# Moving the row products and row sums of the adaLN modulation to a later tile step in the attention loop of a DiT block

## The chip, the cores and the metric

One core of a Trainium2 chip runs the whole block as one program. The metric is the device time of one execution in microseconds (us), median of several runs. Engines are named as in the profile: PE is TensorE (PEld its weight loads), ACT is ScalarE, DVE is VectorE, POOL is GpSimd, and SP is the queue that issues the DMAs. Each engine works through its own list of instructions in order and waits at semaphores for the others.

## The reference

Two layers over 1024 latent tokens of width 1024: layer 0 mixes tokens by multi-head latent attention (8 heads, 256 context tokens as extra keys), layer 1 by a short gated convolution. Each is followed by a SwiGLU network. Every sub-layer is modulated by vectors that a linear map of the condition gives (adaLN):

```python
sh1, sc1, g1, sh2, sc2, g2 = jnp.split((silu_c @ ada_w[i] + ada_b[i])[:, None, :], 6, axis=-1)
...
h = modulate(rmsnorm(x, norm_mix[i]), sh1, sc1)
y, y_c = mla_mixer(h, h_c, ...)          # scores, softmax, values, w_o
x = x + g1 * y
x = x + g2 * swiglu(modulate(rmsnorm(x, norm_ffn[i]), sh2, sc2), ffn_w_gate[i], ffn_w_up[i], ffn_w_down[i])
```

The product `silu_c @ ada_w` is one vector times a matrix of 1024 by 6144 for each layer. The change is about where a part of this small product is done while attention runs.

## The kernel before, in words

Attention works in groups. A group is one head and one half (512) of the queries; there are 16, four (`gb` 0 to 3) in each pass of a loop, three passes in the loop and a fourth written out behind it. Every float32 matrix product is done as three products of rounded halves (`mm3`, lines 482 to 484 in the trace: hi by hi, lo by hi, hi by lo). A group goes over ten key tiles `k`. At each k PE transposes a tile of the softmax output (item T, L866), ACT copies it from PSUM rounded (`pt_hi`, L1216), DVE takes the rest (`pt_lo`, L1530), and two steps later PE multiplies it with the values (item PV). Between them PE computes scores of the next group (S, L800 to L805), DVE takes their maximum (M, L1765), and ACT the exponential (X, L1253). `group_script` writes the order of all these items once, and every engine walks through that same list, doing only its own part.

The odd groups also prepare the queries of a coming head: at k = 4 item W, at k = 5 and 6 items R0 and R1, at k = 7 and 8 items Q0 and Q1. For an R item PE projects, ACT copies the result to `qsb` (L1212), DVE shuffles it to `qsh` (L1691), and POOL rotates it by position with two products and a sum (`rotate`, L2124, L2125, L2128), 128x512 each.

T, OH, B, W, R and Q share two PSUM banks in turn, a ring: PE may begin an entry when the entry two before it has been read by ACT, and for T, W and Q by DVE too.

Into this order the modulation is woven. Of `ada_w`, 32 rows of outputs (128 each, held as 128x1024) are handled in attention, two for each group. SP loads a row into one of two buffers (`mod_in`, L571), POOL multiplies it by SiLU(c) (`mod_product`, L2153, semaphore `mod_p` when done), and ACT sums the products along the free axis in place (L1276, semaphore `mod_c` when done). There is a single product buffer, `mod_prod`, so product and sum alternate strictly. POOL places a product at the PV items of `MOD_AT`, ACT a sum at the PV items of `MOD_SUM_AT`. POOL waits for no PV item; these entries only set where the product stands among POOL's rotations.

In the last pass there are no query items. Instead ACT and DVE round the tiles of `w_o` (`w_hi`, `wo_lo`) and the heads' outputs (`o_hi`, `o_lo`) there, at the places of the table `PREP`, and in the last group PE multiplies the two (`out_part`, L845 to L847).

Of the kernel before, what the change touches and what calls it, by code (L numbers as in the profile page):

```python
# [94 lines left out]
SPLIT_KINDS = {"T", "W", "Q"}  # L95
QUERY_STAGE = (("W", 0), ("R", 0), ("R", 1), ("Q", 0), ("Q", 1))
NORM_AT = {4: 0, 8: 1, 12: 2}
MOD_AT = {1: 0, 3: 1}
MOD_SUM_AT = {3: 0, 5: 1}
PARTS_AT = {6: (0,), 7: (1,), 8: (2,), 9: (3,), 0: (4,), 1: (5, 6), 2: (7,), 3: (8,), 4: (9, 10), 5: (11,)}  # L100
EXP_AT = {9: 0, 2: 1, 4: 2, 6: 3}
EARLY_PARTS = 4
# [2 lines left out]
def group_script(gb, last):  # L105

    out = []

    def scores(k):
        group = gb + 2 if k >= 6 else gb + 1
        if last and group > 3:
            return
        for n in PARTS_AT[k]:
            out.append(("S", group, n))
            if n % 3 == 2:  # L120
                out.append(("M", group, n // 3))

    for k in range(KT):
        if k > 0:
            out.append(("PV", gb, k))
        group, at = (gb, k + 2) if k + 2 < KT else (gb + 1, k + 2 - KT)
        if not (last and group > 3):
            out.append(("T", group, at))
        if k in EXP_AT:
            group = gb + 2 if k == 9 else gb + 1  # L130
            if not (last and group > 3):
                out.append(("X", group, EXP_AT[k]))
        scores(k)
        if k == 0:
            out.append(("PV", gb, 0))
        if k == 1:
            out.append(("OH", gb, 0))
        if k == 3:
            out.append(("B", gb, 0))
        if k == 8 and not (last and gb == 3):  # L140
            out.append(("V", gb + 1, 0))
        if gb % 2 == 1 and not last:
            if k == 1:
                out.append(("HW", gb, 0))
            if 4 <= k <= 8:
                kind, half = QUERY_STAGE[k - 4]
                out.append((kind, gb, half))
        if gb % 2 == 0 and not (last and gb == 2):
            if k == 3:
                out.append(("UV", gb, 0))  # L150
            if k in (0, 4):
                out.append(("F", gb, k // 4))
    return out
# [142 lines left out]
def build(nc, x_t, ctx_t, cc, c_row, ada_pe, ada_rows, vec, consts, rope, head_w, stream, out_t):  # L296
# [790 lines left out]
    def _(act):  # L1087
# [53 lines left out]
        def ada_row_out(group, bank):  # L1141

            act.wait_ge(ada_mm, 2 * group + 2)
            copy(ada_row[:, 0:HT], ps[:, bank, :]).then_inc(ada_row_a, 1)
# [87 lines left out]
        def prepare(what, n, half=None):  # L1232

            if what == "wo":
                top("out", 0, "wo", n, (q_ready, HEADS))
            else:
                split_head(n, half)
# [19 lines left out]
        def item(kind, gb, k, group_n=0):  # L1257

            if kind == "X":
                exp_tile(gb, k)  # L1260
            elif kind in RING_KINDS:
                ring_out(kind, k, gb, head_parity(gb), group_n)
            elif kind == "HW":
                head_hi()
            elif kind == "UV":
                value_hi(head_parity(gb))

        def group(gb, last_pass, group_n):
            for kind, turn, k in group_script(gb, last_pass):
                item(kind, turn, k, group_n)  # L1270
                if kind == "PV":
                    if k in MOD_SUM_AT:
                        n = 2 * gb + MOD_SUM_AT[k]
                        C.add("mod_p")
                        act.wait_ge(mod_p, C.at("mod_p"))
                        nc.scalar.activation(mod_prod[:], mod_prod[:], ACT.Copy, accum_out=mod_new[:, n:n + 1])\  # L1276
                            .then_inc(mod_c, 1)
                        C.add("mod_c")
                    if last_pass and (gb, k) in PREP:
                        prepare(*PREP[gb, k])  # L1280
# [16 lines left out]
        for b in range(3):  # L1297
            n = min(4, KT - 4 * b)
# [11 lines left out]
        with act.Fori(0, passes) as i:  # L1310
            C.enter(i, {"rg": RING_PASS, "mx": 16, "in_head": 32, "q_ready": 2, "pv": 40,
                        "mod_p": 8, "mod_c": 8, "mod_out": 1})
            for gb in range(4):
                group(gb, False, i * 4 + gb)
            mods_to_place(i)
            C.leave(passes)
        for gb in range(4):
            group(gb, True, 4 * passes + gb)
# [787 lines left out]
    def _(pool):  # L2106
# [35 lines left out]
        def rotate_queries(k):  # L2142
            C.add("q_sh")
            pool.wait_ge(q_sh, C.at("q_sh"))
            rotate(qsb[k][:], qsh[k][:], k, q_rot)

        def mod_product(k, first):
            C.add(f"in_mod{k}", 16)
            pool.wait_ge(in_mod[k], C.at(f"in_mod{k}"))
            if not first:  # L2150
                pool.wait_ge(mod_c, C.at("mod_c"))
            C.add("mod_c")
            nc.gpsimd.tensor_tensor(mod_prod[:], mod_raw[:, k, :], row_a[:], ALU.mult).then_inc(mod_p, 1)  # L2153

        def group(gb, last_pass):
            for kind, _, k in group_script(gb, last_pass):
                if kind == "R":
                    rotate_queries(k)
                if kind == "PV" and k in MOD_AT:
                    mod_product(MOD_AT[k], False)  # L2160

# [113 lines left out]
```

## Time and profile before

| | |
|---|---|
| median of 3 runs | 2549.69 us (2548.94 to 2551.09) |
| the profiled execution, its own time | 2549.69 us |
| its span in the trace | 2548.3 us |
| PE busy | 2456.2 us, 96% of the span |
| DVE, ACT, POOL busy | 49%, 28%, 15% |
| chain that ended last, by engine | PE 87%, DVE 7%, ACT 2% |

Times in the trace count from the start of the span. Attention's loop and its last pass lie from about 168 to 640 us; the first network, the convolution and the second network follow. A busy PE is the sum of its matmuls as the profile models their ends. A row of the timeline has in brackets how long the engine was idle before the instruction and which instruction released it.

### The profile page before, as it was taken

What the parts mean: (1) busy time and instruction counts of PE and PEld (TensorE: products, weight loads), DVE (VectorE), ACT (ScalarE), POOL (GpSimd) and SP (SyncE); (2) the same over time, 40 slices, a digit from 0 to 9 for tenths busy, and PEclk for the clock granted to TensorE, in tenths of its full rate; (3) what the DMA queues carried; (4) which work ended last, traced back from release to release, by engine and by line L of the source; (5) the groups of instructions that cost most, each with busy time, mean ns of one, the idle gap of its engine ahead of it and who ended that gap; (6) DMA issues with size and microseconds to landing.
All of it is one profiled execution on the core that took longest, in us unless ns stands there. A gap on an engine that the chain in (4) does not pass through costs nothing.

```text
span 2548.3 us, 28635 instructions
## 1 busy us (share of the span) xinstructions
PE 2456.2 (96%) x11405; PEld 2020.8 (79%) x11405; DVE 1257.2 (49%) x1840; ACT 706.7 (28%) x1090; POOL 369.7 (15%) x215
## 2 busy tenths in 40 slices
PE   6889999999989999999999999999999999999998
PEld 4677788877878888888888788888788888888886
DVE  7556666666574433333333663454733333333334
ACT  5245555554332222222211421111411111111112
POOL 4222232321231111111110300001200000000002
PEclk9889999999999999999999999999999999999999
DMA  7001111122222222222221211121011111111111
GB/s 274 32 23 48 39 39 47 39 75 91 75 91 91 91 91 83 81 86 85 89 75 50 66 42 42 50 67 33 25 43 48 50 50 50 50 50 50 50 33 66
DMA packets 48047, 163.30 MB, mean 64 GB/s; under 512 B 5184, under 2 KB 6592, under 8 KB 47808
## 3 DMA queue, kind: packets, MB, share of 16 engines
q1 hardware_dynamic: 47936, 161.72, 19.0%
q8 instruction: 81, 1.33, 0.2%
q14 instruction: 30, 0.25, 0.0%
HBM read 157.51 MB, written 4.19 MB: 63 GB/s over the span
## 4 chain that ended last, share of the span: by engine, by line
PE 87%; DVE 7%; ACT 2%; issue 1%; DMA 1%; POOL 1%; SPq 0%; DVEq 0%; ACTq 0%; POOLq 0%
PE ps L482 25%; PE ps L484 25%; PE ps L483 25%; PE ps L866 2%; PE ps L800 1%; PE ps L804 1%; PE ps L801 1%; PE ps L802 1%; PE ps L805 1%; DVE h_lo L1871 1%; PE ps L845 1%; DVE mx_raw L1765 1%; PE ps L847 1%; PE ps L846 1%; DVE tmp L1864 1%
## 5 line engine op out<-in xcount | busy, mean ns | idle before, releaser
L482 PE MATMUL ps<-h_hi,w_hi 128*128 128x512 f32 x1792 | 701.2, 391 | 15.1 <-DVE h_lo L1871 15.1
L483 PE MATMUL ps<-h_lo,w_hi 128*128 128x512 f32 x1792 | 698.6, 390 | 0.0
L484 PE MATMUL ps<-h_hi,w_lo 128*128 128x512 f32 x1792 | 698.5, 390 | 0.0
L1891 DVE TENSOR_TENSOR ab<-ab,ps 128x512 f32<-128x512 f32 x88 | 60.5, 687 | 735.6 <-PE ps L484 715.9
L482 PEld LDWEIGHTS ps<-h_hi,w_hi 128*128 128x128 f32 x1792 | 337.1, 188 | 90.0 <-DVE h_lo L1871 20.6
L484 PEld LDWEIGHTS ps<-h_hi,w_lo 128*128 128x128 f32 x1792 | 337.3, 188 | 70.5
L483 PEld LDWEIGHTS ps<-h_lo,w_hi 128*128 128x128 f32 x1792 | 337.3, 188 | 69.3
L1719 DVE SCALAR_TENSOR_TENSOR x<-ps,mods,x 128x512 f32<-128x512 f32 x448 | 325.5, 748 | 104.5 <-PE ps L484 85.8
L482 PE MATMUL ps<-g_hi,w_hi 128*128 128x512 f32 x832 | 325.7, 392 | 3.7 <-DVE x L1719 2.9
L484 PE MATMUL ps<-g_hi,w_lo 128*128 128x512 f32 x832 | 324.4, 390 | 0.0
L483 PE MATMUL ps<-g_lo,w_hi 128*128 128x512 f32 x832 | 324.3, 390 | 0.0
L1340 ACT ACTIVATE ab<-ps 128x512 f32<-128x512 f32 x88 | 52.6, 597 | 912.3 <-PE ps L484 912.3
L2113 POOL TENSOR_TENSOR acc<-acc,sq 128x512 f32<-128x512 f32 (+1 forms) x66 | 91.8, 1392 | 1245.0 <-ACT sq L1102 1241.4
L1122 ACT CAST w_hi<-raw 128x1024 fp32r<-128x1024 f32 x172 | 173.6, 1051 | 288.9 <-PE ps L484 245.5
L1530 DVE TENSOR_TENSOR w_lo<-raw,w_hi 128x1024 fp32r<-128x1024 f32 x168 | 203.1, 1224 | 20.9 <-ACT w_hi L1122 20.8
L482 PEld LDWEIGHTS ps<-g_hi,w_hi 128*128 128x128 f32 x832 | 156.4, 188 | 39.6 <-DVE x L1719 4.9
L2188 POOL TENSOR_TENSOR mod_raw_f<-mod_raw_f,row_f 128x1024 f32<-128x1024 f32 x48 | 115.1, 2409 | 491.3 <-DMA mod_raw_f<-ada_rows 491.0
L484 PEld LDWEIGHTS ps<-g_hi,w_lo 128*128 128x128 f32 x832 | 156.6, 188 | 32.8
L483 PEld LDWEIGHTS ps<-g_lo,w_hi 128*128 128x128 f32 x832 | 156.6, 188 | 32.2
L1530 DVE TENSOR_TENSOR pt_lo<-ps,pt_hi 128x512 fp32r<-128x512 f32 x160 | 108.8, 688 | 118.3 <-ACT pt_hi L1216 118.3
L1216 ACT CAST pt_hi<-ps 128x512 fp32r<-128x512 f32 x160 | 93.6, 585 | 130.7 <-PE ps L866 130.4
L2153 POOL TENSOR_TENSOR mod_prod<-mod_raw,row_a 128x1024 f32<-128x1024 f32 x32 | 76.6, 2393 | 276.1 <-ACT mod_prod L1276 242.9
(259 smaller groups left out, 2800.4 us busy)
## 6 DMA issues: line engine op xcount, KB each, us to landing
raw<-stream SPq DMA_DIRECT2D x172, 512.0 KB, 3.6
mod_raw_f<-ada_rows SPq DMA_DIRECT2D x48, 512.0 KB, 4.5
mod_raw<-ada_rows SPq DMA_DIRECT2D x32, 512.0 KB, 3.6
ada_ring<-ada_pe SPq DMA_DIRECT2D x16, 512.0 KB, 12.5
x<-x_t SPq DMA_DIRECT2D x8, 512.0 KB, 7.2
out_t<-x SPq DMA_DIRECT2D x16, 256.0 KB, 2.0
hraw<-head_w SPq DMA_DIRECT2D x8, 384.0 KB, 3.1
x0a<-x_t SPq DMA_DIRECT2D x2, 1024.0 KB, 6.7
```

Of the source, the lines that this page charges most:

```text
L482: nc.tensor.matmul(out, w[0][wi], a[0][ai], start=start, stop=False)
L483: nc.tensor.matmul(out, w[0][wi], a[1][ai], start=False, stop=False)
L484: return nc.tensor.matmul(out, w[1][wi], a[0][ai], start=False, stop=stop)
L1122: copy(dst, raw[k][:]).then_inc(t_hi, 1)
L1216: copy(pt_hi[:, (10 * gb + k) % 4, :], ps[:, bank, :]).then_inc(ra, 1)
L1340: nc.scalar.activation(ab[unit % 2][:], ps[:, 2 * (unit % 2), :], ACT.Silu).then_inc(sil, 1)
L1530: return nc.vector.tensor_tensor(dst, full, hi.bitcast(F32), ALU.subtract)
L1719: nc.vector.scalar_tensor_tensor(out=x[:, m, HALF[half]], in0=ps[:, out_bank(d, m), :], scalar=mods[:, gate + m:gate + m + 1], in1=x[:, m, ...
L1891: nc.vector.tensor_tensor(ab[unit % 2][:], ab[unit % 2][:], ps[:, 2 * (unit % 2) + 1, :], ALU.mult)\
L2113: nc.gpsimd.tensor_tensor(acc_of(j)[:, 0:cols], acc_of(j)[:, 0:cols], sq[C.n["sqa"] % 2][:, 0:cols], ALU.add).then_inc(sqa, 1)
L2153: nc.gpsimd.tensor_tensor(mod_prod[:], mod_raw[:, k, :], row_a[:], ALU.mult).then_inc(mod_p, 1)
L2188: nc.gpsimd.tensor_tensor(mod_raw_f[n % 2][:], mod_raw_f[n % 2][:], row_f[:], ALU.mult).then_inc(modf_p, 1)
```

## The change

The product and the sum now have one table. A group's two products stand on POOL's list at the PV items of k = 5 and k = 7 (before: 1 and 3), and its two sums on ACT's list at the same two places (before: 3 and 5). Nothing is added or removed.

```diff
-MOD_AT = {1: 0, 3: 1}
-MOD_SUM_AT = {3: 0, 5: 1}
+MOD_AT = {5: 0, 7: 1}
...
                 if kind == "PV":
-                    if k in MOD_SUM_AT:
-                        n = 2 * gb + MOD_SUM_AT[k]
+                    if k in MOD_AT:
+                        n = 2 * gb + MOD_AT[k]
                         C.add("mod_p")
                         act.wait_ge(mod_p, C.at("mod_p"))
```

The lists of PE, DVE and SP are the same as before. First, POOL's list in an odd group of the loop, before: the two products (`mod_prod`), then the two rotations (`qsb_128` is R0, `qsb_129` is R1). Line numbers of the changed kernel are one lower.

```order
L2151 REGISTER_ALU [waits s_in_mod0]
L2153 TENSOR_TENSOR mod_prod<-mod_raw,row_a 128x1024 [waits s_mod_c]
L2151 REGISTER_ALU [waits s_in_mod1]
L2153 TENSOR_TENSOR mod_prod<-mod_raw,row_a 128x1024 [waits s_mod_c]
L2144 ISA
L2124 TENSOR_TENSOR qsb_128<-qsb_128,tab 128x512 [waits s_in_tab,s_q_sh]
L2125 TENSOR_TENSOR qsh_130<-qsh_130,tab 128x512
L2127 REGISTER_ALU
L2128 TENSOR_TENSOR qsb_128<-qsb_128,qsh_130 128x512 [waits s_gp]
L2144 REGISTER_ALU
L2124 TENSOR_TENSOR qsb_129<-qsb_129,tab 128x512 [waits s_in_tab,s_q_sh]
```

The same place of POOL's list with the change:

```order
L2152 TENSOR_TENSOR mod_prod<-mod_raw,row_a 128x1024 [waits s_mod_c]
L2143 ISA
L2123 TENSOR_TENSOR qsb_128<-qsb_128,tab 128x512 [waits s_in_tab,s_q_sh]
L2124 TENSOR_TENSOR qsh_130<-qsh_130,tab 128x512
L2126 REGISTER_ALU
L2127 TENSOR_TENSOR qsb_128<-qsb_128,qsh_130 128x512 [waits s_gp]
L2143 REGISTER_ALU
L2123 TENSOR_TENSOR qsb_129<-qsb_129,tab 128x512 [waits s_in_tab,s_q_sh]
L2124 TENSOR_TENSOR qsh_131<-qsh_131,tab 128x512
L2126 REGISTER_ALU
L2127 TENSOR_TENSOR qsb_129<-qsb_129,qsh_131 128x512 [waits s_gp]
L2150 REGISTER_ALU [waits s_in_mod1]
```

The second product of an odd group has moved behind both rotations; the first still stands ahead of them.

Second, ACT's list in the same odd group around k = 6 and 7, before: the last exponential, the copy of R1, then the copies of tile 9 and of Q0.

```order
L1253 ACTIVATE pbuf,rsum<-ps,nmax 128x1280 [waits s_mx]
L1202 REGISTER_ALU
L1212 COPY qsb_129<-ps 128x512 [waits s_rg]
L1202 REGISTER_ALU
L1215 REGISTER_ALU [waits s_rg]
L1216 CAST pt_hi<-ps 128x512 [waits s_pv]
```

With the change:

```order
L1252 ACTIVATE pbuf,rsum<-ps,nmax 128x1280 [waits s_mx]
L1201 REGISTER_ALU
L1211 COPY qsb_129<-ps 128x512 [waits s_rg]
L1274 REGISTER_ALU
L1275 ACTIVATE mod_prod,mod_new<-mod_prod 128x1024 [waits s_mod_p]
L1201 REGISTER_ALU
```

The group's second sum now stands between the copy of R1 and the copy of tile 9.

Third, ACT's list in the second group (`gb` 1) of the last pass, before, from k = 2 to k = 8 (`raw_110` is the second tile of `w_o`):

```order
L1253 ACTIVATE pbuf,rsum<-ps,nmax 128x1280 [waits s_mx]
L1276 ACTIVATE mod_prod,mod_new<-mod_prod 128x1024 [waits s_mod_p]
L1122 CAST w_hi<-raw_110 128x1024 [waits s_q_ready,s_in_raw1]
L1216 CAST pt_hi<-ps 128x512 [waits s_pv,s_rg]
L1218 COPY inv_rows<-ps 128x512 [waits s_rg]
```

With the change, first the same place and then k = 6 to 8 of the group:

```order
L1252 ACTIVATE pbuf,rsum<-ps,nmax 128x1280 [waits s_mx]
L1121 CAST w_hi<-raw_110 128x1024 [waits s_q_ready,s_in_raw1]
L1215 CAST pt_hi<-ps 128x512 [waits s_pv,s_rg]
L1217 COPY inv_rows<-ps 128x512 [waits s_rg]
...
L1252 ACTIVATE pbuf,rsum<-ps,nmax 128x1280 [waits s_mx]
L1275 ACTIVATE mod_prod,mod_new<-mod_prod 128x1024 [waits s_mod_p]
L1215 CAST pt_hi<-ps 128x512 [waits s_pv,s_rg]
L1229 CAST o_hi0a<-o 128x512
```

The sum has left the place ahead of the rounding of `w_o` and now stands ahead of tile 9, with a rounding of a head's output (`o_hi`, and `o_lo` on DVE) behind it. The third group of the last pass has the same order at k = 6 to 8.

## Rows read from the trace of the kernel before

**Rows 1.** The page, part 4: the chain that ended last.
```profile
PE 87%; DVE 7%; ACT 2%; issue 1%; DMA 1%; POOL 1%; SPq 0%; DVEq 0%; ACTq 0%; POOLq 0%
```

**Rows 2.** Waits on DVE's pt_lo, 168 to 516 us: total us, times, longest.
```profile
PE ps L866 <- DVE pt_lo L1530: 0.3, 1, 0.3
```

**Rows 3.** Same stretch, PE's weight loads.
```profile
PEld ps L866 <- DVE pt_lo L1530: 3.3, 13, 0.6
```

**Rows 4.** Who waited for L1276 (us, times).
```profile
  POOL mod_prod L2153: 242.9, 19
```

**Rows 5.** Timeline of POOL in an odd group: start, us, idle before and releaser.
```profile
273.85 1.29 POOL L2124 TENSOR_TENSOR qsb<-qsb,tab 128x512 f32<-128x512 f32 x1 [7.53 <-DVE qsh L1691]
...
280.34 1.29 POOL L2128 TENSOR_TENSOR qsb<-qsb,qsh 128x512 f32<-128x512 f32 x1
281.59 2.39 POOL L2153 TENSOR_TENSOR mod_prod<-mod_raw,row_a 128x1024 f32<-128x1024 f32 x1
```

**Rows 6.** Timeline of ACT in the same odd group.
```profile
262.69 1.07 ACT L1276 ACTIVATE mod_prod<-mod_prod 128x1024 f32<-128x1024 f32 x1
...
263.73 0.59 ACT L1216 CAST pt_hi<-ps 128x512 fp32r<-128x512 f32 x1
...
275.56 0.59 ACT L1212 COPY qsb<-ps 128x512 f32<-128x512 f32 x1 [0.56 <-PE ps L484]
276.75 0.58 ACT L1216 CAST pt_hi<-ps 128x512 fp32r<-128x512 f32 x1 [0.60 <-PE ps L866]
```

**Rows 7.** Timeline of DVE there, its work on tile 9.
```profile
277.37 0.69 DVE L1530 TENSOR_TENSOR pt_lo<-ps,pt_hi 128x512 fp32r<-128x512 f32 x1 [0.28 <-ACT pt_hi L1216]
```

**Rows 8.** Timeline of PE there.
```profile
279.69 0.60 PE L866 MATMUL ps<-ident,pbuf 128*128 128x128 f32 x4
...
284.15 0.39 PE L805 MATMUL ps<-kr_lo,qr 128*128 128x512 f32 x1
285.31 0.66 PE L866 MATMUL ps<-ident,pbuf 128*128 128x128 f32 x4 [0.77 <-DVE qa_lo L1530]
```

**Rows 9.** Timeline of PE in the first network's start.
```profile
709.02 0.50 PE L482 MATMUL ps<-h_hi,w_hi 128*128 128x512 f32 x1 [1.72 <-DVE h_lo L1871]
...
714.56 0.80 PE L482 MATMUL ps<-h_hi,w_hi 128*128 128x512 f32 x1 [3.88 <-DVE h_lo L1871]
```

**Rows 10.** Busy us by engine, granted clock, DMA in the stretch behind it.
```profile
714.60:717.80 3.20, 3.20 (x10) 2.62 (x10) 2.89 (x4) 2.47 (x3) 0.00 (x0) 0.50 0.00 0
```

**Rows 11.** Timeline of the last pass, groups 0 and 1.
```profile
546.02 1.22 DVE L1530 TENSOR_TENSOR wo_lo<-raw,w_hi 128x1024 fp32r<-128x1024 f32 x1
...
552.34 1.06 ACT L1276 ACTIVATE mod_prod<-mod_prod 128x1024 f32<-128x1024 f32 x1
...
553.63 2.37 POOL L2153 TENSOR_TENSOR mod_prod<-mod_raw,row_a 128x1024 f32<-128x1024 f32 x1 [18.31 <-ACT mod_prod L1276]
...
554.45 2.63 DVE L1530 TENSOR_TENSOR wo_lo<-raw,w_hi 128x1024 fp32r<-128x1024 f32 x1 [2.60 <-ACT w_hi L1122]
...
557.00 0.68 DVE L1530 TENSOR_TENSOR pt_lo<-ps,pt_hi 128x512 fp32r<-128x512 f32 x1
...
557.73 1.12 PE L866 MATMUL ps<-ident,pbuf 128*128 128x128 f32 x4 [2.75 <-DVE pt_lo L1530]
```

**Rows 12.** Timeline of group 1 of the last pass, k = 7 and 8.
```profile
567.59 0.58 ACT L1216 CAST pt_hi<-ps 128x512 fp32r<-128x512 f32 x1
...
568.81 0.68 DVE L1530 TENSOR_TENSOR o_lo<-o,o_hi0a 128x512 fp32r<-128x512 f32 x1
570.28 0.69 DVE L1530 TENSOR_TENSOR pt_lo<-ps,pt_hi 128x512 fp32r<-128x512 f32 x1 [0.79 <-ACT pt_hi L1216]
```

**Rows 13.** The same place in group 2 of the last pass.
```profile
593.55 0.58 ACT L1216 CAST pt_hi<-ps 128x512 fp32r<-128x512 f32 x1
...
595.66 0.68 DVE L1530 TENSOR_TENSOR pt_lo<-ps,pt_hi 128x512 fp32r<-128x512 f32 x1
...
599.13 0.50 PE L482 MATMUL ps<-pt_hi,tok_hi 128*128 128x512 f32 x1 [2.07 <-DVE olat L1787]
```

## The prediction, made before the run

> **What bounds the kernel now.** I read the chain that ended last first. PE carries 87% of it [rows 1], and all of the changed instructions lie in attention, where the edit can matter only if it makes PE wait or stops it from waiting. So I read next the waits of PE between 168 and 516 us, the twelve groups of the loop. The reader is to see that PE loses almost nothing on `pt_lo` for its transposes: one wait of 0.3 us [rows 2]. Then who waits for the sum L1276: POOL only, 242.9 us in 19 waits [rows 4]. ACT never waited for a product in this stretch, since each product was done long before its sum came up. So the sums' waits are free now. What is not free by itself is the order on POOL, and for that I read the timeline of one odd group, 262 to 286 us.
>
> **The odd groups of the loop (six of them).** In the trace the two rotations run back to back on POOL from 273.85 us; the last instruction of the second starts at 280.34 and the next instruction, a product, at 281.59 and takes 2.39 [rows 5]. There this is the first product of the next group, which nobody needs for long. With the change the second product of this same group stands at that place. It has its row and a free buffer by then (the first sum is done at k = 5), so it takes the same time: done at 281.59 + 2.39 = 283.98.
>
> ACT comes to the matching sum much sooner. The copy of R1 starts at 275.56 and that of tile 9 at 276.75 [rows 6]; the sum stands between them, so ACT waits from about 276.1 to 284.0, some 7.9 us. The wait can't be met earlier: R1 on POOL needs the copy ACT has just made, so rotation and product, most of 8 us, always come after that copy. The sum costs 1.04 from its start to that of the copy behind it (262.69 to 263.73) [rows 6]. Tile 9 is thus copied at 283.98 + 0.05 + 1.04 = 285.07 instead of 276.75. The 0.05 is what lies between the end of `pt_lo` (557.00 + 0.68) and PE's start at 557.73 [rows 11]; I take it for any release.
>
> Queued behind the sum on ACT are tile 9, Q0, tile 10, Q1 and the next exponential. DVE waits for tile 9 first, and everything of DVE's stands behind that. PE has work ahead of it: tile 9's transpose is done, then come one part of scores, Q0 and PV 8. But the next transpose (tile 0 of the next group) takes the ring bank of tile 9, which must have been read by ACT and DVE. DVE starts 0.62 after ACT (276.75 to 277.37) [rows 6, 7], and PE 0.73 after DVE (557.00 to 557.73) [rows 11]: 285.07 + 0.62 + 0.73 = 286.42. In the trace that transpose starts at 279.69 [rows 8]. So PE stands still for 286.42 - 279.69 = 6.7 us, six times: **40.2 us**.
>
> Then the clock. PE waited 1.72 us before 709.02, and its matmuls kept their length; after a wait of 3.88 us at 714.56 they took longer, and for the 3.2 us behind it the granted clock reads 0.50, the lower level of 1.2 GHz [rows 9, 10]. In the last pass a wait of 2.75 us has the same consequence: the transposes at 557.73 take 1.12 [rows 11] where they take 0.60 at 279.69 [rows 8]. A wait of 6.7 us should do so each time. Some 3.2 us at half speed lose 1.6 us of work. At the end of each odd group PE has slack, though: the matmul at 284.15 leaves 0.23 later and the next starts at 285.31 [rows 8], some 0.9 us. The net is 0.7 each, **4.2 us**. From both sides: 0, if the clock stays up or the slack takes all, and 6 x 1.6 = 9.6 more, if the low stretch lasts twice as long.
>
> **The sums at k = 3 that go.** They delay the copy behind them by 1.04 in sixteen groups. The weight loads of PE waited 3.3 us in 13 places for this kind of release [rows 3], but the matmuls only 0.3 [rows 2]; the load runs ahead of the matmul, and an early load gains nothing. I take 0.03 for each of 14, **-0.4 us**, between 0 and -3.3. The page Perfetto Trace Analysis of the Trainium skill, section Identifying the Most-Contended Engine, would have the headroom of TensorE judged by the busy share of the weight loads and not by that of the matmuls; by that the term would be -3.3. Here the starts of the matmuls decide, since the chain runs through them.
>
> In the even groups the second sum now stands ahead of tile 9. The ring there holds no Q0, so tile 9 has two more entries of time; I take nothing.
>
> **The last pass.** There are no rotations there, so no sum waits long. Three places change.
> - Group 1, k = 3. Before, the chain of PE's wait of 2.75 us at 557.73 is: sum at 552.34, rounding of `w_o` on ACT, `wo_lo` on DVE from 554.45 for 2.63, `pt_lo` at 557.00 [rows 11]. The same `wo_lo` took 1.22 at 546.02 [rows 11]. The difference of 1.41 lies beside a product on POOL, 553.63 to 556.00. Sum and product are both gone from here: 1.04 + 1.41 = 2.45 of the wait of 2.75 goes, and with it, since the rest is far below 1.72, the low clock behind it, 1.6: **-4.0 us**. Between -2.4 and -4.4.
> - Group 1, k = 7. The sum now starts at 567.59, where tile 9 is copied, and the product 1.29 later (552.34 to 553.63 [rows 11]): 568.88 to 571.27. DVE's `o_lo`, before at 568.81 for 0.68, comes after tile 9, so at 569.9, into that product. By `wo_lo` it then ends about 0.6 behind the product's end, 571.8; `pt_lo` at 570.28 waits for nothing of that now [rows 12] and would start 1.6 later, on the path to the next scores: **+1.6 us**, between 0 and 2.4.
> - Group 2, k = 7. The same, but there PE has no scores left to hide anything: the sum's 1.04 delays tile 9 (593.55), and `o_lo` falls into the product, so `pt_lo` (595.66) comes 2.1 to 2.4 later, and with it PE's start at 599.13, for which it waited 2.07 [rows 13]: **+2.4 us**. The wait grows above the 2.75 that already brought the low clock: **+1.6 us** more, or 0.
>
> The rule behind the last two has its words in SBUF — State Buffer of the Trainium skill, section Who interferes with whom: a VectorE instruction with two inputs in SBUF contends with a GpSimd instruction that reads SBUF, and the later one waits in full. The trace agrees: 2.63 against 1.22 for the same `wo_lo` [rows 11]. Without it the sum would be some 3 us less at the two places of k = 7.
>
> SP's loads of x and of `w_o` follow the last rows of the modulation in its queue, so they start some 2 us later. Their first use is a group later; I take nothing.
>
> **The sum.** 40.2 + 4.2 - 0.4 - 4.0 + 1.6 + 2.4 + 1.6 = 45.6 us, on the profiled execution's own 2549.69 (span 2548.3 and 1.4 around it), which is also the median. So 2595.3, say **2595 us**, 1.8% slower.
>
> **The rivals.**
> - PE takes up part of the stall. If the slack of 0.9 us at each odd group's end goes against the stall and the clock does not fall, each costs 6.7 - 0.9 = 5.8, six times 34.8, and with all of -3.3 and the last pass at +1.6 this gives 2583. For it: there is such slack. Against it: the slack is itself the length of a chain through ACT and DVE that starts at the transpose and so moves with it.
> - The low clock lasts longer or the delayed chain adds waits: twice the low stretch for each stall, 6 x 1.6 = 9.6 more, 2605.
> - Faster: the product is there when ACT arrives. If POOL had the second product done by 276.1, no stall would exist, and what remains are the k = 3 gains and, if `o_lo` does not meet the products, nothing against them: -0.4 - 4.0 = 2545. It decides at 7.9 us of earliness on POOL. For it: sums never waited before [rows 4]. Against it: POOL's list has both rotations ahead of the product, and they start at 273.85 only.
> - No difference: the table sets nothing that PE feels, because PE works ahead by more than I count, or the gain and the stall cancel. It would need 8 us of work ahead; the ring leaves it 3.
>
> **How the numbers follow.** The forecast has 0.70, the smaller stall 0.13, the longer clock 0.12, faster 0.03, no difference 0.02. The range goes from the smaller stall to just short of the longer clock, 2582 to 2604. A run of this kernel tells 0.2%, about 5 us, from no change. Slower 0.95, within 0.02, faster 0.03.
>
> **What the profile would show.** In the list of waits a new one, ACT's `mod_prod` for POOL's, six times nearly 8 us, 47 us in all; PE waiting for DVE's `pt_lo` six times, near 6.5 us each; POOL's wait for the sum much shorter in odd groups; granted clock 0.50 for some 3 us behind each. In the last pass no wait of 2.75 us in group 1 and a longer one at the end of group 2. The time from one odd group to the next should grow by about 7.4 us. I am wrong if ACT waits much less than 7 us at k = 7, if PE's wait is clearly shorter than ACT's less 1.2, or if the first network starts less than 35 us later.

## The result and the profile after

The changed kernel took 2593.31 us in the median of four runs (2588.33 to 2593.55), the kernel before 2549.47 us beside it in four (2548.94 to 2551.09). The ratio is 1.0166, 95% interval 1.0153 to 1.0178: 1.7% slower. Forecast were 2595 us and a range of 2582 to 2604. The profiled execution of the changed kernel took 2593.51 us, its span is 2592.2. Against the profiled execution before (2549.69) that is +43.8 us, where the sum of the prediction said +45.6. Line numbers of the changed kernel are one lower.

The page of the changed kernel, its parts 1, 4 and 5: busy times, the chain that ended last, and the transposes of attention (busy, mean ns | PE's idle time ahead of them).

```profile
PE 2466.7 (95%) x11405; PEld 2032.7 (78%) x11405; DVE 1256.1 (48%) x1840; ACT 705.3 (27%) x1090; POOL 369.3 (14%) x215
...
PE 75%; issue 12%; DVE 5%; POOL 3%; DMA 2%; ACT 2%; SPq 0%; POOLq 0%; ACTq 0%; DVEq 0%
...
L865 PE MATMUL ps<-ident,pbuf 128*128 128x128 f32 x640 | 100.1, 280 | 39.8 <-DVE pt_lo L1529 39.8
```

The busy time of PE rose by 10.5 us with the same work in the same 11405 matmuls, and 39.8 us of waiting stand ahead of the transposes. The chain, which ran 87% through PE before [rows 1], now shows 75% and a new share "issue" of 12%. That share is not used here: the waits and the starts on each engine explain the time without it.

The waits of the changed kernel in attention, 168 to 570 us (total us, times, longest):

```profile
...
DVE pt_lo L1529 <- ACT pt_hi L1215: 139.4, 79, 8.5
...
ACT mod_prod L1275 <- POOL mod_prod L2152: 46.7, 6, 7.8
...
PE ps L865 <- DVE pt_lo L1529: 39.2, 7, 6.5
...
PE ps L481 <- DVE pt_lo L1529: 4.9, 6, 0.8
```

The second line (ACT's sum waits for POOL's product) did not exist before: no sum waited for its product then. The third (PE's transposes wait for `pt_lo`) was 0.3 us in one wait [rows 2]. The wait passes from ACT (7.8 us) by way of DVE (8.5) to PE (6.5), six times. In rows of the timeline, in the odd group that answers to [rows 5 to 8]:

```profile
282.35 0.59 ACT L1211 COPY qsb<-ps 128x512 f32<-128x512 f32 x1 [0.57 <-PE ps L483]
...
287.12 1.26 POOL L2127 TENSOR_TENSOR qsb<-qsb,qsh 128x512 f32<-128x512 f32 x1
288.34 2.34 POOL L2152 TENSOR_TENSOR mod_prod<-mod_raw,row_a 128x1024 f32<-128x1024 f32 x1
290.71 1.06 ACT L1275 ACTIVATE mod_prod<-mod_prod 128x1024 f32<-128x1024 f32 x1 [7.77 <-POOL mod_prod L2152]
291.76 0.56 ACT L1215 CAST pt_hi<-ps 128x512 fp32r<-128x512 f32 x1
292.36 0.69 DVE L1529 TENSOR_TENSOR pt_lo<-ps,pt_hi 128x512 fp32r<-128x512 f32 x1 [8.51 <-ACT pt_hi L1215]
293.11 1.12 PE L865 MATMUL ps<-ident,pbuf 128*128 128x128 f32 x4 [6.47 <-DVE pt_lo L1529]
```

The first row is ACT's copy of R1. It ends at 282.94. ACT's next instruction is the sum, and all that ACT has to do behind it waits with it, until POOL has rotated R1 (last instruction at 287.12) and made the product behind it (288.34 to 290.68). The sum starts at 290.71. Tile 9 is copied at 291.76, DVE has its rest at 292.36, and only then may PE transpose the first tile of the next group, at 293.11. Those four transposes take 1.12 us where they took 0.60 [rows 8].

That longer duration is the clock. Windows of the changed kernel around this wait (length; busy us and count of PE, PEld, DVE, ACT, POOL; granted clock; DMA share, GB/s):

```profile
291.00:293.00 2.00, 0.00 (x0) 0.00 (x0) 0.64 (x2) 1.81 (x4) 1.07 (x1) 0.50 0.50 123
293.00:297.00 4.00, 3.89 (x14) 3.51 (x15) 2.70 (x4) 0.58 (x1) 1.28 (x1) 0.50 0.17 70
...
299.00:301.00 2.00, 2.00 (x12) 1.64 (x12) 1.93 (x5) 2.00 (x5) 0.00 (x0) 1.00 0.00 0
```

The clock reads 0.50 (1.2 GHz) already inside the wait, where it costs nothing, and for some 4 us of work behind it: the low stretch lasts from 290.3 to 297.2.

In the last pass the timeline of the changed kernel shows at the places of [rows 11 to 13]:

```profile
595.68 1.23 DVE L1529 TENSOR_TENSOR wo_lo<-raw,w_hi 128x1024 fp32r<-128x1024 f32 x1 [1.57 <-ACT w_hi L1121]
597.56 0.66 PE L865 MATMUL ps<-ident,pbuf 128*128 128x128 f32 x4 [0.32 <-DVE pt_lo L1529]
...
607.21 2.40 POOL L2152 TENSOR_TENSOR mod_prod<-mod_raw,row_a 128x1024 f32<-128x1024 f32 x1 [3.07 <-ACT mod_prod L1275]
608.18 1.97 DVE L1529 TENSOR_TENSOR o_lo<-o,o_hi0a 128x512 fp32r<-128x512 f32 x1
...
635.58 1.94 DVE L1529 TENSOR_TENSOR o_lo<-o,o_hi0a 128x512 fp32r<-128x512 f32 x1
635.72 0.79 PE L481 MATMUL ps<-pt_hi,tok_hi 128*128 128x512 f32 x1 [1.09 <-DVE pt_lo L1529]
...
641.20 0.79 PE L481 MATMUL ps<-pt_hi,tok_hi 128*128 128x512 f32 x1 [1.61 <-DVE olat L1786]
```

The wait of 2.75 us in group 1 has become 0.32 with `wo_lo` back at 1.23 us, and `o_lo`, 0.68 before [rows 12], takes 1.97 and 1.94 at the two places of k = 7, where the products now lie. Here the low clock began at 635.1, inside PE's wait of 1.09 us ahead of the matmul at 635.72, and lasted until 645.3.

**Where the 43.8 us are.** Three instructions of PE stand in the same order in both kernels and cut the span: the transpose with which attention's loop begins, the transposed sums of the first group of the last pass, and the first network's matmul behind the wait of 3.88 us [rows 9]. Here are the three of the changed kernel:

```profile
168.65 0.66 PE L865 MATMUL ps<-ident,pbuf 128*128 128x128 f32 x4 [0.34 <-DVE pt_lo L1529]
...
569.49 1.05 PE L887 MATMUL ps<-inv_diag,ones 128*128 128x128 f32 x8
...
758.15 0.79 PE L481 MATMUL ps<-h_hi,w_hi 128*128 128x512 f32 x1 [3.87 <-DVE h_lo L1870]
```

and of the kernel before (the third stands in [rows 9], at 714.56):

```profile
169.62 0.66 PE L866 MATMUL ps<-ident,pbuf 128*128 128x128 f32 x4 [0.34 <-DVE pt_lo L1530]
...
527.25 1.06 PE L888 MATMUL ps<-inv_diag,ones 128*128 128x128 f32 x8
```

Differences of such rows give the table below, for the profiled execution of each kernel (the experiments are those of the next section; the last column takes the spans as the profiles give them, to 0.1 us):

| kernel | attention starts at | loop | last pass, to the network | rest of the span |
|---|---|---|---|---|
| before | 169.62 | 357.63 | 187.31 | 1833.7 |
| changed | 168.65 | 400.84 | 188.66 | 1834.1 |
| products early, sums late | 169.38 | 357.39 | 189.80 | 1833.3 |
| loop alone | 170.17 | 400.89 | 188.60 | 1833.1 |
| last pass alone | 170.63 | 357.68 | 188.23 | 1835.0 |
| product between the rotations | 170.79 | 376.48 | 189.10 | 1834.1 |
| last pass spread | 169.22 | 357.73 | 184.71 | 1834.6 |
| small products, order of before | 167.05 | 357.19 | 185.86 | 1833.5 |
| small products, changed order | 170.63 | 400.83 | 186.00 | 1833.8 |

The change lies in the second and third of these times: +43.2 us in the loop and +1.35 in the last pass. Attention started 1.0 us earlier, and the rest took 0.3 longer; together +43.9, the difference of the spans. The start of attention scatters from 167.05 to 170.79 us over nine executions, although nothing ahead of it was changed. It goes with the clock ahead of it: the granted clock from 0 to 166 us averages 0.92 in the execution that starts at 167.05, 0.89 in the five that start from 168.65 to 170.17, and 0.88 in the three from 170.63 to 170.79. A difference of one or two us is therefore better read in the table than in the medians.

### The profile page after: what moved, and what is told of

The parts are those of the page before. It is cut to its first block, busy times and chain, and to the rows that moved or that the text cites. A ratio compares the mean times of both kernels' runs of the same rounds, so it can differ in the third digit from the quotient of the medians.

```text
span 2592.2 us, 28635 instructions
## 1 busy us (share of the span) xinstructions
PE 2466.7 (95%) x11405; PEld 2032.7 (78%) x11405; DVE 1256.1 (48%) x1840; ACT 705.3 (27%) x1090; POOL 369.3 (14%) x215
## 3 DMA queue, kind: packets, MB, share of 16 engines
q1 hardware_dynamic: 47936, 161.72, 18.9%
## 4 chain that ended last, share of the span: by engine, by line
PE 75%; issue 12%; DVE 5%; POOL 3%; DMA 2%; ACT 2%; SPq 0%; POOLq 0%; ACTq 0%; DVEq 0%
PE ps L481 23%; PE ps L482 23%; PE ps L483 23%; DVE h_lo L1870 1%; POOL mod_prod L2152 1%; PE ps L844 1%; PE ps L846 1%; PE ps L845 1%; DVE tmp L1863 1%; DMA mod_raw<-ada_rows 1%; DVE x L1718 1%; POOL qsb L2123 1%; POOL qsh L2124 1%; PE ps L865 1%; DMA ada_ring<-ada_pe 1%
## 5 line engine op out<-in xcount | busy, mean ns | idle before, releaser
L481 PEld LDWEIGHTS ps<-g_hi,w_hi 128*128 128x128 f32 x832 | 156.6, 188 | 39.8 <-DVE x L1718 5.0
L865 PE MATMUL ps<-ident,pbuf 128*128 128x128 f32 x640 | 100.1, 280 | 39.8 <-DVE pt_lo L1529 39.8
L865 PEld LDWEIGHTS ps<-ident,pbuf 128*128 128x128 f32 x640 | 81.2, 144 | 63.9 <-DVE pt_lo L1529 43.8
```

What stands on the lines that cost most here:

```text
L481: nc.tensor.matmul(out, w[0][wi], a[0][ai], start=start, stop=False)
L865: last = nc.tensor.transpose(ps[:, bank, j * P:(j + 1) * P], pbuf[:, 4 * (gb % 2) + j, k * P:(k + 1) * P], ident[:])
```

## The experiments

The medians of the kernel before beside them were 2549.86 us (2544.31 to 2552.02, 19 runs) for the first four variants and 2549.9 us (2547.1 to 2552.59, 21 runs) for the other three.

**Products early, sums late.** The loop's cost is put down to the product's place behind both rotations. Here the products keep their old place ahead of them, and only the sums take the new one:

```diff
 MOD_AT = {1: 0, 3: 1}
-MOD_SUM_AT = {3: 0, 5: 1}
+MOD_SUM_AT = {5: 0, 7: 1}
```

> The products stand where they stood before the change (k = 1 and 3, ahead of the rotations), the sums where the change puts them (k = 5 and 7). If the stall comes from the second product standing behind both rotations on POOL, it is gone in all six odd groups: ACT waits for no product, PE for no pt_lo of tile 9, and only the last pass's +1.4 us (read from the two traces) is left: about 2551 us. Rival, that the sums' new place on ACT (k = 7, ahead of tile 9) costs PE the time whatever POOL does: then each odd group still loses some us, 2570 us or more.

Measured: 2551.06 us (10 runs), ratio 1.0006 (0.9996 to 1.0015). In its list of waits, 168 to 570 us, ACT waits for no product, and PE's waits on DVE are these:

```profile
...
PE ps L482 <- DVE pt_lo L1530: 5.7, 7, 0.8
...
PE ps L866 <- DVE qa_lo L1530: 4.8, 6, 0.9
...
PE ps L866 <- DVE pt_lo L1530: 0.7, 2, 0.3
```

So a sum ahead of tile 9 costs nothing in the loop that can be measured when its product is there. The loop takes 357.39 us, against 357.63. This run shows that the late sums alone do not bring the loop's loss: it comes only with the product behind the rotations.

Its last pass took 2.5 us more than before, where +1.4 was expected. Some 1.4 of that belong to a second low stretch of the clock: from 573.02 to the wait for `olat` at 599.86 it takes 26.84 us, and the variant with the last pass alone, with the same order there and the clock up, 25.44 (574.54 to 599.98). The low clock began at 572.6, inside a PE wait of 0.82 us that follows one of 1.37.

**The two parts of attention apart.** The tables were split by pass: the new places in the loop alone, then in the last pass alone.

```diff
-MOD_AT = {1: 0, 3: 1}
-MOD_SUM_AT = {3: 0, 5: 1}
+MOD_AT = ({5: 0, 7: 1}, {1: 0, 3: 1})
+MOD_SUM_AT = ({5: 0, 7: 1}, {3: 0, 5: 1})
...
```

The first table of a pair holds for the loop, the second for the last pass. This is the loop alone; for the last pass alone the two tables of each pair change places.

> The changed tables in the loop's three passes, the former ones in the last pass. If the growth is 7.26 us for each of six odd groups (from the start of one product to that of the next pass's in both traces), 43.5 us: about 2593 us less 1.4, so 2592 us. Rival, that the last pass carries more of the growth: below 2588 us.

> The former tables in the loop, the changed ones in the last pass alone. From the marks of PE in both traces: group 1 gains 2.45, group 2 loses 2.28 and then 1.6 to the low clock: +1.4 us, 2550.9 us. Rival, that the last pass is a gain by itself (the wait of 2.75 us at k = 3 gone, nothing lost to the collisions): -4.0 us, 2545.5 us.

Measured: loop alone 2593.41 us (4 runs), ratio 1.0172 (1.0155 to 1.0189); last pass alone 2551.05 us (10 runs), 1.0007 (0.9998 to 1.0017). The waits with the loop's part alone:

```profile
...
ACT mod_prod L1276 <- POOL mod_prod L2153: 46.7, 6, 7.8
...
PE ps L866 <- DVE pt_lo L1530: 39.3, 7, 6.5
```

They are those of the full change, and so is the time of the loop (400.89 us). With the last pass alone the loop keeps its 357.68. In the last pass gain and loss nearly cancel: +0.9 us there, where the prediction's four terms add up to +1.6. The loop's variant shows how far the clock alone moves this part: its last pass has the old order and still took 1.3 us more than before. PE's wait of 2.75 us is there, and the low clock too, a little later: the transposes still took 0.66 us (1.12 in the kernel before), and the clock fell at 602.5, 0.9 us behind their start. First their row, then the windows ahead of the low stretch and at its end (it lasts from 602.5 to 605.9):

```profile
601.54 0.66 PE L866 MATMUL ps<-ident,pbuf 128*128 128x128 f32 x4 [2.75 <-DVE pt_lo L1530]
```

```profile
600.00:602.00 2.00, 0.46 (x5) 0.46 (x5) 2.00 (x3) 0.00 (x0) 0.00 (x0) 1.00 0.47 102
...
604.00:606.00 2.00, 2.00 (x6) 1.54 (x6) 0.00 (x0) 1.56 (x4) 0.30 (x1) 0.53 0.64 260
```

It fell a second time at 643.4, behind the wait of 2.07 us for `olat` that left it up in the kernel before, and 1.2 us were lost from there to the network (116.65 us against 115.43).

**The product between the rotations.** If ACT waits for what POOL has ahead of the product, one rotation fewer must shorten the wait by a rotation. The second product goes behind R0 and ahead of R1, with the sums as in the change:

```diff
-MOD_AT = {1: 0, 3: 1}
-MOD_SUM_AT = {3: 0, 5: 1}
+MOD_AT = {5: 0, 6: 1}
+MOD_SUM_AT = {5: 0, 7: 1}
```

> The second product of a group stands on POOL at k = 6, behind the rotation R0 and ahead of R1; the sums are at k = 5 and 7. If POOL's order sets the stall, the product is done one rotation (3.87 us) earlier: ACT waits 3.9 us instead of 7.8 and PE 2.6 instead of 6.5. With the low clock behind it as before (0.7 net) 6 x 3.3 = 20 us and the last pass's 1.4: 2571 us. If the clock stays up at the shorter wait, 2567 us. Rival, that the stall does not scale with the product's lateness (ACT waits as long for another reason): 2590 us or more.

Measured: 2572.29 us (4 runs), ratio 1.0088 (1.0071 to 1.0105), half of the loss; the loop takes 376.48 us, 18.9 more than before. First its waits in the same stretch, then its timeline in the odd group, with the same transposes of the next one:

```profile
...
ACT mod_prod L1276 <- POOL mod_prod L2153: 24.2, 6, 4.1
...
PE ps L866 <- DVE pt_lo L1530: 16.7, 7, 2.8
```

```profile
281.50 2.39 POOL L2153 TENSOR_TENSOR mod_prod<-mod_raw,row_a 128x1024 f32<-128x1024 f32 x1
283.92 1.06 ACT L1276 ACTIVATE mod_prod<-mod_prod 128x1024 f32<-128x1024 f32 x1 [4.01 <-POOL mod_prod L2153]
...
286.32 1.11 PE L866 MATMUL ps<-ident,pbuf 128*128 128x128 f32 x4 [2.72 <-DVE pt_lo L1530]
...
348.79 0.66 PE L866 MATMUL ps<-ident,pbuf 128*128 128x128 f32 x4 [2.74 <-DVE pt_lo L1530]
```

ACT's wait falls from 7.8 to 4.1 us and PE's from 6.5 to 2.8, by 3.7 each: the rotation of R1, three instructions of some 1.3 us [rows 5]. Two waits of the same length in the same program had different consequences, though: behind 2.72 us the transposes took 1.12, behind 2.74 us 0.66. The windows behind the two waits:

```profile
287.00:292.00 5.00, 5.00 (x17) 4.16 (x16) 3.49 (x9) 1.18 (x2) 3.03 (x2) 0.50 0.02 7
349.00:355.00 6.00, 5.60 (x33) 4.57 (x32) 5.05 (x12) 3.22 (x6) 3.53 (x2) 1.00 0.06 25
```

The clock fell behind three of the six waits, and stayed at 1.00 behind the other three. So the length of a wait near 2.7 us does not settle by itself whether the clock falls.

**Only the gain of the last pass.** The order of the loop is that of before. In the last pass the sums leave the places ahead of the `w_o` roundings that PE's wait of 2.75 us came from, and those at k = 7 go to other places; the products follow by their single buffer:

```diff
+LAST_SUM_AT = {(0, 3): 0, (0, 5): 1, (1, 5): 2, (2, 3): 3, (2, 5): 4, (3, 1): 5, (3, 3): 6, (3, 5): 7}
...
```

> The loop as before the change. In the last pass the eight sums stand at (group, k) = (0,3) (0,5) (1,5) (2,3) (2,5) (3,1) (3,3) (3,5): none ahead of the rounding of w_o in group 1, none at k = 7, and the spare one in the last group, where PE is busy without a gap. Theory: the wait of 2.75 us and the low clock behind it go (-4.0) and no o_lo that matters meets a product: 2545.5 us. Rival, that the gain in group 1 is given back elsewhere (at group 1's end, as in the changed kernel): 2549.5 us.

Measured: 2547.72 us (2544.13 to 2549.22, 11 runs), ratio 0.9991 (0.9982 to 1.0000), at the edge of what can be told from no change, and less than the 4.0 us expected. Its timeline at the place of [rows 11] and at that of [rows 13]:

```profile
553.08 1.23 DVE L1531 TENSOR_TENSOR wo_lo<-raw,w_hi 128x1024 fp32r<-128x1024 f32 x1 [1.56 <-ACT w_hi L1123]
554.96 0.66 PE L867 MATMUL ps<-ident,pbuf 128*128 128x128 f32 x4 [0.32 <-DVE pt_lo L1531]
...
594.62 2.36 POOL L2154 TENSOR_TENSOR mod_prod<-mod_raw,row_a 128x1024 f32<-128x1024 f32 x1 [7.15 <-ACT mod_prod L1277]
594.86 2.40 DVE L1790 CAST olat_hi<-olat 128x512 fp32r<-128x512 f32 x1
594.88 0.80 PE L483 MATMUL ps<-pt_hi,tok_hi 128*128 128x512 f32 x1 [2.07 <-DVE olat L1788]
```

The window behind the last of them:

```profile
595.00:597.50 2.50, 2.50 (x6) 2.02 (x7) 2.47 (x2) 0.00 (x0) 1.98 (x1) 0.50 1.03 418
```

The wait of 2.75 us is down to 0.32. The last pass takes 184.71 us, 2.6 less than before. By its rows, 2.5 of it were gained up to these transposes (527.25 to 557.73 before, 526.95 to 554.96 here), where the prediction's term without its clock says 2.45, and 1.5 from there to the wait of 2.07 us (41.40 to 39.92), for the low clock behind 557.73 is gone. But behind the wait of 2.07 us, which left the clock up in the kernel before (the matmul at 599.13 took 0.50 [rows 13]), the clock fell here (0.80), and 1.35 were lost again on the way to the network. The window of the kernel before behind the same wait:

```profile
599.80:602.30 2.50, 2.50 (x13) 2.02 (x12) 1.66 (x3) 0.00 (x0) 0.00 (x0) 1.00 1.04 416
```

A product does meet work of DVE here: the cast `olat_hi`, 0.43 us in the kernel before (at 599.11), takes 2.40. It does not reach PE: the part from the wait for `olat` to the network takes 116.78 us here and 116.81 in the changed order with small products, where the clock falls too and no such product lies.

**Products of the last pass cut to 8 columns.** This takes the length away from the products that VectorE's roundings lie beside, and leaves their place. The sums are the same, so 8 of the 32 modulation values are not computed rightly. First in the kernel before, then in the changed one:

```diff
-            nc.gpsimd.tensor_tensor(mod_prod[:], mod_raw[:, k, :], row_a[:], ALU.mult).then_inc(mod_p, 1)
+            nc.gpsimd.tensor_tensor(mod_prod[:, 0:cols], mod_raw[:, k, 0:cols], row_a[:, 0:cols], ALU.mult).then_inc(mod_p, 1)
...
-                    mod_product(MOD_AT[k], False)
+                    mod_product(MOD_AT[k], False, 8 if last_pass else D)
```

> The kernel before, with the products of the last pass cut on POOL to 8 of 1024 columns; sums and waits stand as they were, so 8 of the 32 modulation values are not computed rightly. If wo_lo takes 2.63 us because a product runs beside it on POOL, it now takes 1.22, the wait of PE at k = 3 in group 1 falls from 2.75 to 1.34 and the low clock behind it goes: -1.4 and -1.6, 2546.5 us. Rival, that wo_lo is long there for another reason: 2549.5 us and wo_lo at 2.6.

> The changed kernel with the products of the last pass cut in the same way. The loop keeps its 43.5 us. In the last pass o_lo at k = 8 of groups 1 and 2 should take 0.68 instead of 1.97 and 1.94 us: -1.3 in group 1 and -1.3 in group 2, where the sum's own 1.04 stays: 2590.8 us, or 2589 with the low clock at the end of group 2 gone too. Rival, no collision: 2593.4 us.

Measured: with the order of before 2546.15 us (2544.48 to 2548.08, 10 runs), ratio 0.9986 (0.9977 to 0.9995); with the changed order 2592.78 us (2592.34 to 2593.43, 4 runs), 1.0171 (1.0155 to 1.0187). The timeline of the first, at the place of [rows 11]:

```profile
551.44 1.23 DVE L1530 TENSOR_TENSOR wo_lo<-raw,w_hi 128x1024 fp32r<-128x1024 f32 x1 [2.60 <-ACT w_hi L1122]
...
553.32 0.66 PE L866 MATMUL ps<-ident,pbuf 128*128 128x128 f32 x4 [1.34 <-DVE pt_lo L1530]
```

`wo_lo` takes 1.23 us instead of 2.63 with the same sum ahead of it on ACT: the 1.4 us come from the product beside it, as the prediction had it. PE's wait falls by the same 1.41, from 2.75 to 1.34, and the transposes are back at 0.66. The last pass takes 185.86 us, 1.45 less than before and not the 3.0 expected: 1.40 were gained up to these transposes (524.24 to 553.32) and 1.46 from there to the wait for `olat` (39.94 us), but the clock fell behind that wait, and 1.41 were lost on the way to the network (116.84). So the agreement of the median with the 2546.5 us expected is in part luck: in the profiled execution attention also started 2.6 us earlier than in that of the kernel before.

In the changed order both `o_lo` of k = 7 (the expectation counts them to k = 8) fall from 1.97 and 1.94 to 0.68:

```profile
610.15 0.68 DVE L1530 TENSOR_TENSOR o_lo<-o,o_hi0a 128x512 fp32r<-128x512 f32 x1
...
616.46 0.50 PE L482 MATMUL ps<-pt_hi,tok_hi 128*128 128x512 f32 x1 [0.82 <-DVE pt_lo L1530]
...
636.29 0.68 DVE L1530 TENSOR_TENSOR o_lo<-o,o_hi0a 128x512 fp32r<-128x512 f32 x1
...
640.65 0.79 PE L482 MATMUL ps<-pt_hi,tok_hi 128*128 128x512 f32 x1 [2.08 <-DVE olat L1787]
```

The last pass takes 186.00 us where the changed kernel needs 188.66. Both collisions reach the path: from the transposes of k = 3 to the end of group 1 it is 1.29 us less (597.56 to 615.78 in the changed kernel, 599.53 to 616.46 here), and from there to the wait for `olat` 1.23 less (615.78 to 641.20, and 616.46 to 640.65). In the medians only 0.5 of these 2.7 us can be seen, and 2592.78 lies nearer to the rival's 2593.4 than to the 2590.8 expected; that the collisions cost time is shown by the rows and not by the medians. Attention started 2.0 us later in this profiled execution than in that of the changed kernel, by the scatter told above, and each median is one of four runs.

## Why the prediction was right, and where its terms were off

- **ACT's wait and PE's wait in the odd groups: right.** 7.9 us were forecast on ACT, 7.8 measured; 6.7 on PE, 6.5 measured; together 39.2 us of waits on `pt_lo` (0.3 before) against 40.2. The two causes are shown apart: the products ahead of the rotations end the loss, and one rotation fewer takes 3.7 us off both waits. PE's wait is ACT's less 1.3, near the 1.2 of the forecast, so PE had no more work to fill it with than was put down.
- **The clock in the loop: the mechanism right, its two sizes too small, and they cancel.** A low stretch comes with each of the six waits, but it lasts 6.8 us and not 3.2. It begins inside the wait, and only 4.9, 4.1, 3.5, 3.3, 3.2 and 3.1 us of it lie behind the six waits (4.1 at 293.11), where PE is at work. At half speed that costs 1.8 us on average, where 1.6 was put down. Wait and clock make 8.3 us for an odd group, and the loop grew by 43.2, 7.2 for each. So 1.1 of slack was used up, where 0.9 was put down; most of it are the waits for `qa_lo`, some 0.8 us in each odd group before, which are gone from the list. The net was forecast as 0.7 and measures 7.2 - 6.5 = 0.7.
- **The sums at k = 3: too small to tell.** Forecast -0.4 in the loop. With the sums late and the products in their old place the loop took 0.24 less than before; but with an unchanged loop the table has +0.10 and -0.44. These runs show that -3.3, the bound by the weight loads, is not there.
- **Group 1 of the last pass, k = 3: right.** From the transposed sums of the pass's first group to these transposes the changed kernel takes 28.07 us (569.49 to 597.56) and the one before 30.48 (527.25 to 557.73): 2.41 less, forecast 2.45. The low clock that goes with it was put at 1.6, and the run with the sums spread has 1.5.
- **The collision of group 1, k = 7: right in place, smaller in size.** 1.29 us by the run with small products, where 1.6 was forecast. `o_lo` took 1.97 instead of 0.68. The Trainium skill, SBUF — State Buffer, section Who interferes with whom, has the VectorE instruction with two inputs in SBUF contend with a GpSimd instruction that reads SBUF; the traces agree, with 2.63 against 1.23 for `wo_lo` and 1.97 against 0.68 for `o_lo`.
- **End of group 2: the sizes right, the form wrong.** The waits did not gather in one of over 2.75 us for `olat`. They are 1.32 and 1.09 for `pt_lo` and 1.61 for `olat`, and the clock fell already inside the second, at 635.1 us. From the transposes of k = 3 in group 1 to the wait for `olat` the changed kernel takes 43.64 us and the one before 41.40. That is 2.24 more, forecast 2.4 (-1.6 + 1.6 + 2.4). Group 2's own part is 2.28 (615.78 to 641.20, 575.99 to 599.13 before), forecast 2.4; the low clock costs nothing there that shows, since the last pass alone takes 25.44 us for the same part with the clock up and the changed kernel 25.42. From there to the network it takes 116.95 against 115.43: 1.5 for the low clock, forecast 1.6.

In the loop +43.2 stand against a forecast of 44.0 (40.2 + 4.2 - 0.4), and in the last pass +1.35 against +1.6. The term that missed most is the stall itself, 6.5 us for 6.7 six times, 1.2 us in all. The rival of the longer clock had its low stretch doubled indeed, but not its price, since nearly half of it fell into a wait. The rival of the smaller stall was right that the slack is used up, but it took the slack for a relief of the stall and left out the clock.

What stays open: what decides whether waits of 1 to 2.8 us are followed by the low clock, and why the clock ahead of attention, and with it attention's start, differs between executions of the same instructions. Both were seen, neither was tested.

## What to carry to other kernels

A wait that has never cost anything may be free only because of what stands ahead of the producer on its own engine. Before a producer is moved down a list, read what it passes: here the product went behind two rotations that can't start before the very engine that waits for it has done a copy, so the wait could not be met however early ACT's other work was. And when two edits come together, try each alone: the late sum by itself cost the loop nothing, so its whole loss came with the late product.

## What the runs showed of the hardware

- The granted clock can fall inside a long wait: it reads 0.50 from 290.3 us on, with PE at work from 293.11 only.
- Shorter waits of PE bring the lower clock in some executions and not in others. That of 2.07 us for `olat` left the clock at 1.00 in the kernel before, and the clock fell in or just behind it in the loop's variant, in the last pass alone, with the sums spread and in both runs with small products. Of six waits of about 2.7 us in one execution three were followed by it; that of 2.75 us was, in both executions that have it (at 557.5 and 602.5 us). Of two waits of 1.32 and 1.09 us, 2.5 us apart, the second had the fall of the clock inside it in the changed kernel and in the one with the product between the rotations, and not in the last pass alone. That of 1.72 us was not followed by it [rows 9]. All six waits of 6.5 us were.
- A low stretch behind such a shorter wait in the last pass moved the time by 1.1 to 2.0 us (116.56 to 117.44 us from the wait for `olat` to the network, against 115.43 with the clock up), so a gain of this size can come and go with the clock alone.
- An instruction of DVE can lose more than its own length to one of POOL: `o_lo` of 0.68 us lasted 1.97 beside a product of 2.40, and the cast `olat_hi` of 0.43 us lasted 2.40 beside a product of 2.36.
